# Sampled attention: cache pages turned by VectorE, scores as 64-row tiles

**Trace summary.** The page is one execution under the profiler, slowest core; times in us unless marked ns, Lnnn a source line. Parts: engine busy times, 40 slices in busy tenths (PEclk is TensorE's granted clock), DMA queues, the critical chain, the costliest instruction groups (busy, mean ns, idle before and its releaser), DMA issues. The chain is left out here.

```text
span 2634.8 us, 48106 instructions
## 1 busy us (share of the span) xinstructions
PE 2423.4 (92%) x19566; PEld 1899.0 (72%) x19566; DVE 1170.0 (44%) x2273; ACT 857.8 (33%) x1783; POOL 659.4 (25%) x705
## 2 busy tenths in 40 slices
PE   6999999999799999699999998899989959999991
PEld 5999999999688888445666665666653538888871
DVE  6375664332257776335555555444442441111115
ACT  5157741141123232225455554344421111111112
POOL 0220000011145555133333331444420120010103
PEclk9999999999789999799999999899999969999996
DMA  4572233334344533310000000767636038999876
GB/s 144 167 241 72 89 104 105 112 127 142 104 131 114 150 96 95 113 45 25 26 25 26 25 25 20 274 238 279 242 120 226 33 119 287 320 329 319 320 278 218
DMA packets 184202, 390.22 MB, mean 148 GB/s; under 512 B 35489, under 2 KB 127045, under 8 KB 163118
## 3 DMA queue, kind: packets, MB, share of 16 engines
q1 hardware_dynamic: 148509, 236.82, 27.3%
q0 software_dynamic: 35504, 150.71, 15.7%
HBM read 306.54 MB, written 89.85 MB: 150 GB/s over the span
## 5 line engine op out<-in xcount | busy, mean ns | idle before, releaser
L136 PE MATMUL pi_acc<-hT_hi,pi_w_hi 128*128 128x352 f32 (+1 forms) x1152 | 378.3, 328 | 0.0
L136 PE MATMUL pi_acc<-hT_lo,pi_w_hi 128*128 128x352 f32 (+1 forms) x1152 | 371.3, 322 | 0.0
L136 PE MATMUL pi_acc<-hT_hi,pi_w_lo 128*128 128x352 f32 (+1 forms) x1152 | 371.3, 322 | 0.0
L136 PEld LDWEIGHTS pi_acc<-hT_hi,pi_w_hi 128*128 128x128 f32 x1152 | 217.2, 189 | 4.0 <-issue 3.8
L136 PEld LDWEIGHTS pi_acc<-hT_lo,pi_w_hi 128*128 128x128 f32 x1152 | 217.0, 188 | 4.0 <-issue 3.8
L136 PEld LDWEIGHTS pi_acc<-hT_hi,pi_w_lo 128*128 128x128 f32 x1152 | 216.9, 188 | 0.0
L1657 PE MATMUL at_sc<-at_keyT,at_qT 96*128 96x512 f32 (+5 forms) x480 | 161.1, 443 | 3.2 <-POOL at_qT L1587 2.3
L1913 ACT ACTIVATE at_p<-at_sc,at_nm 16x16 f32<-16x16 f32 (+5 forms) x144 | 100.7, 699 | 155.4 <-DVE at_nm L1776 154.3
L2704 PEld LDWEIGHTS ex_gu<-ex_xT,wg 128*128 128x128 f32 x1056 | 132.8, 201 | 19.7 <-issue 19.7
L1774 DVE TENSOR_REDUCE at_mx<-at_sc 16x1 f32<-16x16 f32 (+5 forms) x144 | 101.3, 704 | 95.8 <-PE at_sc L1661 94.8
L2429 PE MATMUL po_acc<-po_w,po_mix 128*128 128x512 f32 (+1 forms) x288 | 128.5, 600 | 10.3 <-DMA po_w<-w_out 10.3
(11 more groups left out here) (498 smaller groups left out, 4624.2 us busy)
## 6 DMA issues: line engine op xcount, KB each, us to landing
wg<-w_gate SPq DMA_DIRECT2D x33, 1024.0 KB, 6.0
wu<-w_up SPq DMA_DIRECT2D x33, 1024.0 KB, 8.2
wd<-w_down SPq DMA_DIRECT2D x33, 1024.0 KB, 8.6
pi_piece<-w_in SPq DMA_DIRECT2D x64, 384.0 KB, 3.4
expert_out<-pi_zero POOLq DMA_DIRECT2D x33, 512.0 KB, 12.0
expert_out<-ex_y SPq DMA_DIRECT2D x33, 512.0 KB, 8.6
projT<-pi_xr POOLq DMA_DIRECT2D x24, 524.0 KB, 3.2
convT<-pi_yn POOLq DMA_DIRECT2D x24, 512.0 KB, 2.9
```

Source lines behind the costliest of these rows:

```text
L136: last = nc.tensor.matmul(out, lhs[a], rhs[b], start=(start and i == 0), stop=(stop and i == 2))
```

**Old kernel.**

- median of 3 runs: 2643.1 us (2636.36 to 2643.4)
- span of the profiled execution: 2634.8 us
- TensorE busy in the span: 2423.4 us (92%)
- VectorE, ScalarE, GpSimd busy: 1170.0, 857.8, 659.4 us (44%, 33%, 25%)
- DMA moved over the span: 390.22 MB, mean 148 GB/s
- sampled attention: from about 1644 to about 1972 us of the span

**Computes.**

```python
def mla_sample(q_nope, q_rope, c_new, kr_new, w_uk, w_uv, cache_kv_latent, cache_k_rope, page_table):
    q_lat = jnp.einsum('bshn,chn->bshc', q_nope, w_uk).astype(f32)
    ...
    def page_step(carry, pages):
        m, l, acc = carry
        c = cache_kv_latent[pages].astype(f32)
        kr = cache_k_rope[pages].astype(f32)
        s = (jnp.einsum('bshc,bpc->bshp', q_lat, c) + jnp.einsum('bshr,bpr->bshp', qr, kr)) * MLA_SCALE
        m_new = jnp.maximum(m, s.max(-1))
        corr = jnp.exp(m - m_new)
        p = jnp.exp(s - m_new[..., None])
        return (m_new, l * corr + p.sum(-1), acc * corr[..., None] + jnp.einsum('bshp,bpc->bshc', p, c)), None
    ...
    (m, l, acc), _ = lax.scan(page_step, init, page_table.T)
    ... # the new token's own row, by the same update
    o = jnp.einsum('bshc,chv->bshv', acc / l[..., None], w_uv.astype(f32))
```

**Modification.**

- The pages are turned by VectorE, in blocks of 32x32, straight from the loaded rows into latT and ropT; TensorE's transposes of them, the PSUM tile tp, its copies cT and GpSimd's regrouping of the rope rows are gone.
- A block transpose leaves the 128 partitions in four groups of 32 cache-row positions. Scores are products of 64 rows (two groups), with a q that is block-diagonal over the two groups (q4), 32 columns out and 256 columns moving: 9 blocks of the latent and rope width x 2 halves of the array x 4 sequences a step.
- Each head has two running maxima and sums, one for each parity of the position group; they are merged after the last step.
- p is turned by four TensorE transposes instead of eight, and eight ScalarE copies put it into a block-diagonal pT that is cleared once.
- The loads use ten page slots of one sequence each in place of three of four sequences, and values(t) follows score(t) directly on TensorE.

```diff
@@ -1921,87 +1922,89 @@
     nc, d = k.nc, k.dram
     R, G = PAGE_ROWS, PAGE_SETS
     STEPS = 2 * G
+    SLOT = 10
     W = HEADS
+    Q = 32
+    CB = CL // Q
+    HB = CB // 2
+    HC = HB * Q
...
+        place = s.sb("as_place", [P, 2])
+        qlat = s.sb("as_qlat", [P, 2, NS, 2, W])
+        qrb = s.sb("as_qrb", [P, 2, 4, 2, W])
+        q4 = s.sb("as_q4", [P, CB + 1, NS, 2, W])
+        lat = s.sb("as_lat", [P, SLOT, R * CL])
+        rop = s.sb("as_rop", [P, SLOT, R * ROPE])
+        wukT = lat[:, SLOT - 1, :].rearrange("p (j n) -> p j n", j=KD)
+        latT = s.sb("as_latT", [P, 2, 4, R, HC])
+        ropT = s.sb("as_ropT", [P, 4, R * ROPE])
+        pr = s.sb("as_p", [P, R // 2, 2, 2, Q])
+        pT = s.sb("as_pT", [P, R, 4, 2, W])
...
+        mh = s.sb("as_mh", [P, 1])
+        l, top, ntop, part, whole = (s.sb(f"as_{n}", [P, 2]) for n in ("l", "top", "ntop", "part", "whole"))
+        swap, pair = s.sb("as_swap", [P, 4, 2, W]), s.sb("as_pair", [P, P])
...
-        tp = s.ps("as_tp", [P, 3, BANK])
         sc = s.ps("as_s", [P, 2, BANK])
-        pp = s.ps("as_pp", [P, R, P])
+        pp = s.ps("as_pp", [P, R // 2, P])
         vp = s.ps("as_v", [P, BANK])
-        scf = sc[:].rearrange("p a n -> p (a n)")
+        tw = s.ps("as_o", [P, 2, BANK])
...
+        def spread(copy, blocks):
+
+            for y in blocks:
+                into = slice(Q * y, Q * y + Q)
+                for x in range(4):
+                    of = slice(Q * x, Q * x + Q)
+                    copy(q4[into, x:CB:4, :, y % 2, :], qlat[of, :, :, 0, :])
+                last = copy(q4[into, CB, :, y % 2, :], k.q0T[NOPE:QK].rearrange("p h b -> p b h"))
+            return last
...
+                nc.gpsimd.memset(pT[:], 0.0).then_inc(pT_cleared, 1)
                 for t in range(STEPS):
-                    if t:
-                        regroup(t - 1)
-                    if t == 2:
-                        pool.wait_ge(q_made, 2)
-                    if t >= 3:
-                        pool.wait_ge(pv_done, t - 2)
                     for b4 in range(4):
-                        b = 4 * (t % 2) + b4
+                        n, b = 4 * t + b4, 4 * (t % 2) + b4
+                        y = n % SLOT
+                        if n == SLOT - 1:
+                            pool.wait_ge(q_made, 2)
+                        if n >= SLOT:
+                            pool.wait_ge(pv_done, (n - SLOT) // 4 + 1)
                         at = bass.IndirectOffsetOnAxis(ap=k.rows_of[:, t // 2, b:b + 1], axis=0)
...
-                def turn(t, half):
-                    y, r0 = t % 3, 4 * half
-                    if half == 0:
...
                 def score(t, half):
                     q = t % 2
-                    pe.wait_ge(kept_a, 10 * t + 5 * half + 5)
-                    pe.wait_ge(kept_v, 8 * t + 4 * half + 4)
-                    if t:
-                        pe.wait_ge(expd, t)
-                    else:
-                        pe.wait_ge(new_kept, 1)
-                    nc.tensor.matmul(sc[:, half, :], qrb[:, q, :], cT[:, half, 0, :], start=True, stop=False, skip_group_check=True)
-                    for lc in range(2):
-                        for b4 in range(4):
-                            b = 4 * q + b4
-                            last = nc.tensor.matmul(sc[32 * b4:32 * b4 + W, half, :], qlat[:, lc, b * W:(b + 1) * W], cT[:, half, 1 + 4 * lc + b4, :],
-                                                    start=False, stop=(lc == 1), skip_group_check=True)
+                    pe.wait_ge(turned, 4 * t + 2 * half + 2)
+                    if half == 0:
+                        if t:
+                            pe.wait_ge(expd, t)
+                        else:
+                            pe.wait_ge(new_kept, 1)
+                            pe.wait_ge(q_spread_a, 1)
+                            pe.wait_ge(q_spread_v, 1)
+                    for cj in range(half * HB, CB + 1 if half else HB):
+                        for g in range(2):
+                            mine = slice(64 * g, 64 * g + 64)
+                            for b4 in range(4):
+                                moving = ropT[mine, b4] if cj == CB else latT[mine, half, b4, :, (cj - half * HB) * Q:(cj - half * HB + 1) * Q]
+                                last = nc.tensor.matmul(sc[Q * b4:Q * b4 + Q, g, 0:R * Q], q4[mine, cj, 4 * q + b4].rearrange("p y h -> p (y h)"), moving,
+                                                        start=(cj == 0), stop=(cj == CB))
                     last.then_inc(scored, 1)
 
                 def turn_p(t):
                     pe.wait_ge(expd, t + 1)
                     if t:
-                        pe.wait_ge(p_kept_a, t)
-                        pe.wait_ge(p_kept_v, t)
-                    for r in range(R):
-                        last = nc.tensor.transpose(pp[:, r, :], pr[:, r * P:(r + 1) * P], k.ident[:])
+                        pe.wait_ge(p_kept, t)
+                    for r2 in range(R // 2):
+                        last = nc.tensor.transpose(pp[:, r2, :], pr[:, r2].rearrange("p g e i -> p (g e i)"), k.ident[:])
                     last.then_inc(p_turned, 1)
...
                 def values(t):
-                    y = t % 3
-                    pe.wait_ge(p_kept_a, t + 1)
-                    pe.wait_ge(p_kept_v, t + 1)
+                    pe.wait_ge(p_kept, t + 1)
                     if t:
                         pe.wait_ge(acc_kept, t)
                     for r in range(R):
                         for b4 in range(4):
-                            last = nc.tensor.matmul(vp[32 * b4:32 * b4 + W, 0:CL], pT[:, r, 32 * b4:32 * b4 + W], lat[:, y, b4, r * CL:(r + 1) * CL],
+                            last = nc.tensor.matmul(vp[32 * b4:32 * b4 + 32, 0:CL], pT[:, r, b4].rearrange("p y h -> p (y h)"),
+                                                    lat[:, (4 * t + b4) % SLOT, r * CL:(r + 1) * CL],
                                                     start=(r == 0), stop=(r == R - 1))
                     last.then_inc(pv_done, 1)
 
+                new_token()
                 for t in range(STEPS):
-                    turn(t, 0)
-                    if t:
-                        turn_p(t - 1)
-                    else:
-                        new_token()
-                    turn(t, 1)
                     score(t, 0)
                     score(t, 1)
-                    if t:
-                        values(t - 1)
-                turn_p(STEPS - 1)
-                values(STEPS - 1)
-
+                    turn_p(t)
+                    values(t)
+
+                pe.wait_ge(maxed, STEPS)
+                pe.wait_ge(merged, 3)
+                nc.tensor.matmul(sc[:, 0, 0:2], swap[:].rearrange("p b y h -> p (b y h)"), m[:, :, 0], start=True, stop=True).then_inc(fin_p, 1)
                 pe.wait_ge(fin_v, 3)
+                nc.tensor.matmul(sc[:, 1, 0:2], pair[:], l[:], start=True, stop=True).then_inc(fin_p, 1)
+                pe.wait_ge(fin_v, 7)
...
+                def turn(t, half, z):
+                    n = 4 * t + 2 * z
+                    y = n % SLOT
+                    if half == 0:
+                        dve.wait_ge(pages[y // 2], (n // SLOT + 1) * (4 * 16))
+                    if t and z == 0:
+                        dve.wait_ge(scored, 2 * (t - 1) + half + 1)
+                    last = nc.vector.transpose(latT[:, half, 2 * z:2 * z + 2],
+                                               lat[:, y:y + 2, :].rearrange("p b (r c) -> p b r c", r=R)[:, :, :, half * HC:(half + 1) * HC])
+                    if half:
+                        last = nc.vector.transpose(ropT[:, 2 * z:2 * z + 2], rop[:, y:y + 2, :])
+                    last.then_inc(turned, 1)
...
+                keep_new()
+                turn(0, 0, 0)
+                turn(0, 0, 1)
                 for t in range(STEPS):
                     q, x = t % 2, (t // 2) % 2
-                    keep(t, 0)
+                    turn(t, 1, 0)
+                    turn(t, 1, 1)
                     if t:
-                        keep_p(t - 1)
                         total(t - 1)
-                    else:
-                        keep_new()
-                    keep(t, 1)
-                    dve.wait_ge(scored, 2 * t + 1)
-                    nc.vector.reduce_max(mh[:, 0:1], sc[:, 0, :], AX_X).then_inc(halfmax, 1)
+                        collect(t - 1)
+                    if t + 1 < STEPS:
+                        turn(t + 1, 0, 0)
                     dve.wait_ge(scored, 2 * t + 2)
-                    nc.vector.reduce_max(mh[:, 1:2], sc[:, 1, :], AX_X).then_inc(halfmax, 1)
-                    dve.wait_ge(halfmax, 2 * t + 2)
-                    nc.vector.scalar_tensor_tensor(out=m[:, q, 1 - x:2 - x], in0=mh[:, 0:1], scalar=m[:, q, x:x + 1], in1=mh[:, 1:2],
-                                                   op0=ALU.max, op1=ALU.max).then_inc(maxed, 1)
```

(153 more changed lines are left out.)

24 lines of the change are left out of this document (2 added, 22 removed).

**Effect.**

| | before | after |
|---|---|---|
| median | 2642.69 us (2636.36 to 2643.4) | 2616.71 us (2616.27 to 2617.51) |
| span of the profiled execution | 2634.8 us | 2615.9 us |
| ratio, with 95% interval | | 0.99 [0.9879, 0.9922] |
| TensorE busy in 1780 to 1800 us, granted clock | 20.00 us, 1.00 | 10.37 us, 0.91 |
| one step of the sampled attention | 18.35 us | 16.66 us |

The kernel became 26.0 us faster. The execution of before that was profiled ran 2636.36 us, the fastest of its four, so the two traces differ by only 18.9 us.

What follows compares the result with a forecast made beforehand. TensorE was taken to set the pace; scores, softmax, turning of p and values in series make 15.3 us a step against about 18.5. Sixteen steps save about 50 us, some 10 is given back: 2604 us, between 2580 and 2665.

Steps and rivals of the forecast that it cites:

- TensorE sets the pace, and 8 us of latent transposes a step leave it.: Sampled attention: TensorE busy all 20.00 us of a slice; 64 latent page transposes a step, 8.0 us, come off it.
- VectorE turns the same elements in at most 12.5 us a step, mostly beside other work.: Page turning on VectorE: 9,216 elements per lane, at most 12.5 us a step, from its reduction of 512 in 692 ns.
- Scores cost between 4.1 us (both 64-row halves at once) and 8.2 (one after the other); 5.3 was taken.: Score products on TensorE: 144 instructions a step, 8.2 us at 57 ns each, 4.1 if both halves overlap; estimate 5.3.
- Serial order: reduction, maximum, exponential, turning of p, copies and handovers add 6.4 us.: Between scores and values: reduction 0.7, maximum and negation 0.5, exponential 1.2, p transposes 0.5, copies 2.8, handovers 0.7 us a step.
- Values 3.6 us.: Value products on TensorE, last in the step's serial chain: 3.6 us a step.
- slow case: Row halves don't overlap: scores cost 8.2 us, step over 18 us, kernel ends near 2660 us; slower had chance 0.28.
- the two gaps of 3 us: Each new step leaves TensorE two idle gaps of about 3 us; its clock could slip there, adding to the slower case.
- The longer ending and the spreading of q give back some 10 us.: Outside the steps: merging split maxima at the end and spreading q cost some 10 us of the about 50 saved.
- DMA and pages stay just inside: Beside a 15.3 us step, DMA would need 12.8 us and VectorE at most about 14, so both stay just inside.

**Why the prediction was right, and what it mis-sized.**

The forecast was 2604 us, between 2580 and 2665, and faster; the kernel took 2616.7 us against 2642.7 before, half a per cent above the forecast. The main cause of the gain: TensorE, which had been busy without a gap for a step of 18.35 us, no longer turns the cache pages, and a step of the serial chain that replaced it takes 16.66 us; over 15 steps that is 25.3 us. The main cause of the shortfall against the forecast: in the idle gaps of that chain TensorE's clock fell to half, so that the value products took 6.0 us a step in place of 3.6. With filler transposes in the gaps, which do nothing but keep TensorE busy, the same products took 58.6 us in all in place of 96.1.

- *TensorE sets the pace, and 8 us of latent transposes a step leave it.* Right. In the 20 us from 1780 to 1800 us it was busy all 20.00 before and 10.37 after.
- *VectorE turns the same elements in at most 12.5 us a step, mostly beside other work.* Right: 10.4 us. In the kernel as changed its waits for pages, 65.7 us, cost nothing: with twelve page slots in place of ten they were gone and the time was 2617.7 us.
- *Scores cost between 4.1 us (both 64-row halves at once) and 8.2 (one after the other); 5.3 was taken.* The bound at the fast end was the true one: 128 instructions in 3.68 us at full clock, 4.1 us with the rope part, and 4.5 as the mean of the 16 steps. With the loop order changed so that one half's products all come first, 16 instructions were at work in half a microsecond near the end, where a half was alone, against 32 when they alternate; scores took 5.7 us, and the kernel took 2630.4 us in one run.
- *Serial order: reduction, maximum, exponential, turning of p, copies and handovers add 6.4 us.* Right in size. From one reduction to the start of the values it was 1819.00 - 1813.06 = 5.94 us, and 0.25 more from the end of the last score (1828.84 us) to the next reduction.
- *Values 3.6 us.* This is the term that failed. The figure was that of a kernel whose TensorE never paused; the forecast took the clock as an addition to its slow case and not as part of its own sum, though it counted the two gaps of 3 us itself. In the step whose reduction starts at 1813.06 us the clock fell to 0.50 in the second gap, and the values took 5.79 us; over the 16 steps the mean is 6.0.
- *The longer ending and the spreading of q give back some 10 us.* Too much: 3.7 us at the end and 0.5 at the start.

The sum: values cost about 2.4 us a step more than forecast, scores 0.8 less and the rest 0.2 less, so the forecast step of 15.3 us came out at 16.66, which over 15 steps is 20 us; some 6 us of overcharged start and end went the other way. That the time landed within half a per cent is in part luck: without the scores and the ending priced too high, the miss of the values would have shown in full. The forecast's case for slower, halves that don't overlap, did not occur. Its statement that DMA and pages stay just inside held only because the values were slow: with the gaps filled and ten slots the kernel took 2601.3 us and scores waited 14.7 us for turned pages; with the gaps filled and twelve slots a step took 13.91 us and the kernel 2577.0 us. The step of 15.31 us with ten slots equals the forecast 15.3 by chance: it holds page waits that the forecast did not have, and the chain without them is the 13.91. So of the 39.8 us that the two edits gave beyond the change, 15.4 come with the fillers alone, none with the slots alone (2617.7 us), and the rest only with both.

The Trainium skill, TensorE: Matmul & The Clock Gate, section "Part 1: The HAM clock gate", says that the default state of TensorE's clock is the throttled one and that activity releases it. The traces agree: the clock was 0.50 after the two gaps of the softmax, and 1.00 from 1760 to 1800 us with the gaps filled and twelve slots; with the gaps filled and ten slots, where waits for pages opened other gaps, it was 0.96 in the same 40 us. No run put the value products back beside the next step's page work, so what the serial order costs beyond the clock was read from the trace (5.5 us of idle TensorE a step) and not tried.

**What to carry to other kernels.**

When a change takes work off an engine that was never idle, its remaining terms can't be priced at the old rate: look for the gaps that the new order opens, and price what comes right behind them at the half clock as well as at the full one: here 6.0 us a step against 3.6. Then look for the limit that stands second, since removing the first alone shows only the distance to it: here filling the gaps gave 15.4 us, two more page slots nothing, and both together 39.8. An idle wait on an engine (VectorE's 65.7 us for pages) is no price until the chain that sets the step runs through it.

**What the hardware showed that was not expected.**

Products of the two 64-row halves of the array ran at the same time without loss: in tiles of 64 rows by 32 columns, alternating between the halves, one took 29 ns on average (128 in 3.68 us), against 57 ns for the 128-row value products of the same 256 columns in the kernel before.

The starts in the trace do not keep to the order of the program between the halves. In a kernel whose loop puts all products of one half first, the timeline of a later part of a step's scores has the rope products, which are the last of the first half, among latent products of the second half, which come after them in the program:

```profile
1817.16 0.42 PE L2059 MATMUL as_s<-as_ropT,as_q 64*32 64x256 f32 x4
1817.24 0.40 PE L2059 MATMUL as_s<-as_latT,as_q 64*32 64x256 f32 x4
1817.38 0.43 PE L2059 MATMUL as_s<-as_ropT,as_q 64*32 64x256 f32 x4
1817.46 1.26 PE L2059 MATMUL as_s<-as_latT,as_q 64*32 64x256 f32 x20
```

So in this trace the halves overlapped though the program did not alternate between them. The Trainium skill, TensorE: Matmul & The Clock Gate, section "Part 3: Packing small matmuls — row/col tiling", says that matmuls on different row groups run concurrently, with which the 32 instructions at work against 16 agree, and that they start and end in program order; the starts in this trace do not show that, and here the measurement decides.
